# Modulation sums, the start and the first two units behind a norm, rearranged in a two-block transformer kernel

## The edit

At the start the first weights come in 16 pieces of one block each, block 0 first; ScalarE instead of VectorE copies x, TensorE adds up the squares, the root of the first norm is taken early, and VectorE splits the first unit's weights. The one-column products of blocks 2 to 4 stand in the stick stage, those of block 5 in the stage behind it, those of 6 to 11 in the three `down` stages of the first ffn (2 after each unit), which are unrolled. The ffn's sums end two units earlier. The first two units of a gemm stage behind a norm with shift run together: four products for each high part, then two for each low part; ScalarE makes the second unit's `whi` before the norm. In the norm ahead of a panel, the low parts are made between the tiles.

```diff
...
         steps[-1][1].after_stick = True
+        steps[-1][1].products = (0, [3])
+        steps.append(("mods", 1))
         ffn(0)
-        steps.append(("mods", 1))
+        downs = [st for k, st in steps if k == "gemm" and st.kind == "down" and st.rhs == "mid"]
+        for part, st in enumerate(downs):
+            st.products = (1, [2 * part, 2 * part + 1])
+        steps.append(("mods", 2))
         norm_step(lambda c: NA[:, 2 * DC + c:2 * DC + c + 1], lambda c: MOD[:, 48 + c:49 + c])
+        current_norm[0].for_panel = True
         od = a["od_w_in"][0]
...
+        for (kind, args), (_, st) in zip(steps, steps[1:]):
+            if kind == "norm":
+                st.joint = st.kind != "panel" and not norm_list[args[0]].raw
+                assert not st.joint or st.base % 2 == 0
...
+        def par_bank(t):
+            return bank[(0, 1, 3)[t]][:, 0:P]
+
         FIRST = 2
+
+        def sum_column(c, n=1):
+
+            t, o = (bank[6], 2 * P) if FIRST * DC <= c < 5 * DC else (bank[7], 0)
+            return t[:, o + c:o + c + n]
+
         first_sum = [zt(14, 2), zt(34, 2)]
-        ring_first = [zt(16 + 4 * j, 4) for j in range(4)]
+        ring_first = [zt(16 + 2 * j, 2) for j in range(8)]
+        first_order = [(0, k) for k in range(4)] + [bk for k in range(4) for bk in ((0, k + 4), (1, k))] + [(1, k) for k in range(4, DC)]
+        first_done = [max(i for i, (block, _) in enumerate(first_order) if block == b) + 1 for b in range(FIRST)]
         ada_parts = [dict(blocks=range(FIRST, 6), sums=[zt(2 * b, 2) for b in range(4)], ring=[TMP[:, 2 * j * S:(2 * j + 2) * S] for j in range(4)], before=0),
...
-            return range(16 * part + 16 * l // st.n, 16 * part + 16 * (l + 1) // st.n)
+            n = st.n - 2
+            return range(16 * part + 16 * min(l, n) // n, 16 * part + 16 * min(l + 1, n) // n)
...
+            def first_weights(i):
+                if i >= 8:
+                    sp.wait_ge(s_first, i - 7)
+                sp.dma_start(ring_first[i % 8], ada_source(*first_order[i])).then_inc(s_first_w[i % 8], 16)
+
+            for i in range(4):
+                first_weights(i)
             sp.dma_start(zt(6, 8).rearrange("p (b d) -> p b d", b=NB),
                          a["x"][0].rearrange("(b p) d -> p b d", p=P)).then_inc(s_x, 16)
-
-            for k in range(DC):
-                if k >= 4:
-                    sp.wait_ge(s_first, 2 * (k - 3))
-                sp.dma_start(ring_first[k % 4], ada_source(0, k, FIRST)).then_inc(s_adaw[k % 4], 16)
+            for i in range(4, FIRST * DC):
+                first_weights(i)
+            sp.dma_start(raw[0][:, :].rearrange("p (c n) -> p c n", n=P), stages[0].weights[0](0)).then_inc(w_raw[0], 16)
             sp.dma_start(Z[:, 0:N_MASK * P], a["masks"]).then_inc(s_masks, 16)
...
-            for c in range(DC):
-                pool.wait_ge(n_sq, past(c + 1))
-                pool.wait_ge(n_add, past(1 + c))
-                pool.tensor_tensor(sq_sum, sq_sum, squares[c % 2], ALU.add).then_inc(n_add, 1)
-
...
-                    split(next(s for k, s in steps[at_step:] if k == "gemm"), 0, 0)
                     ni, _, _, shift, _ = st
+                    if ni:
+                        split(next(s for k, s in steps[at_step:] if k == "gemm"), 0, 0)
                     for c in lows_of(ni)[0]:
...
                 hi, lo = {"h": (hhi, hlo), "y": (yhi, ylo), "mid": (mhi, mlo)}[st.rhs]
+                def first_two():
+
+                    u = st.base
+                    for par in range(2):
+                        pe.wait_ge(evac[par], past(u // 2))
+                    pe.wait_ge(s_whi, past(u + 2))
+                    pe.wait_ge(s_wlo, past(u + 2))
+                    for k in range(st.kc):
+                        ready(st, True, "hi", k)
+                        for par in range(2):
+                            for w in (whi, wlo):
+                                pe.matmul(G[par], w[par][:, k * P:(k + 1) * P], hi[:, k * S:(k + 1) * S], start=k == 0 and w is whi, stop=False)
+                    for k in range(st.kc):
+                        ready(st, True, "lo", k)
+                        for par in range(2):
+                            mm = pe.matmul(G[par], whi[par][:, k * P:(k + 1) * P], lo[:, k * S:(k + 1) * S], start=False, stop=k == st.kc - 1)
+                            if k == st.kc - 1:
+                                mm.then_inc(gemm, 1)
+
                 def do(this, before):
                     l, par, u, half = this
+                    if st.joint and l < 2:
+                        if l == 0:
+                            first_two()
+                        return
                     g = G[par]
                     first = isinstance(l, int) and l == 0
...
                     mm.then_inc(gemm, 1)
+                    if st.products:
+                        n = len(st.products[1])
+                        products(*st.products, first=n * (u - st.base), n=n)
                     if first and st.kind == "relu" and norm_fresh[0]:
                         norm_fresh[0] = False
                         pe.wait_ge(n_add, past((DC + 1) * st.norm.sum_index))
                         pe.matmul(bank[2], ones, sq_sum, start=True, stop=True).then_inc(n_ss, 1)
-                run_units(pe, st, do)
+                run_units(pe, st, do, unroll=st.products is not None or st.joint)
...
             pe.wait_ge(s_x, 16)
+
+            def first_square(c):
+
+                pe.wait_ge(n_sq, past(c + 1))
+                mm = pe.matmul(bank[2], ones, squares[c % 2], start=c == 0, stop=c == DC - 1)
+                mm.then_inc(n_add if c < DC - 1 else n_ss, 1)
+
+            pe.wait_ge(n_add, past(2))
             for c in range(DC):
                 if c >= 2:
                     pe.wait_ge(s_xc, c - 1)
+                    pe.wait_ge(n_sq, past(c - 1))
                 for b in range(NB):
                     mm = pe.transpose(bank[5 + c % 2][:, b * P:(b + 1) * P], Z[:, 6 * S + b * D + c * P:6 * S + b * D + (c + 1) * P], ident)
                 mm.then_inc(s_xt, 1)
+                if c:
+                    first_square(c - 1)
+            first_square(DC - 1)
             for t in range(PT_TILES):
                 pe.wait_ge(s_par[t], 16 * n_par[t])
-                pe.transpose(bank[t][:, 0:P], tmp[t][:, 0:P], ident).then_inc(s_pt, 1)
+                pe.transpose(par_bank(t), tmp[t][:, 0:P], ident).then_inc(s_pt, 1)
             def add_up(sums, block):
                 for t in range(DC):
                     c = block * DC + t
-                    mm = pe.matmul(bank[7][:, c:c + 1], sums[:, t * P:(t + 1) * P], ones[:, 0:1], start=True, stop=True)
+                    mm = pe.matmul(sum_column(c), sums[:, t * P:(t + 1) * P], ones[:, 0:1], start=True, stop=True)
                 mm.then_inc(s_red, 1)
-            pe.wait_ge(s_first, 2 * DC)
+            def products(part, blocks, first=0, n=None):
+
+                q = ada_parts[part]
+                for i in range(first, first + (n or DC * len(blocks))):
+                    b, t = blocks[i // DC], i % DC
+                    if t == 0 or i == first:
+                        pe.wait_ge(s_acc, past(q["before"] + DC * (b + 1)))
+                    c = q["blocks"][b] * DC + t
+                    mm = pe.matmul(sum_column(c), q["sums"][b][:, t * P:(t + 1) * P], ones[:, 0:1], start=True, stop=True)
+                    if t == DC - 1:
+                        mm.then_inc(s_red, 1)
+
             for b in range(FIRST):
+                pe.wait_ge(s_first, first_done[b])
                 add_up(first_sum[b], b)
-
-            def mods(part):
-                q = ada_parts[part]
-                if part == 0:
-                    pe.wait_ge(stk["output_low"], past(8))
-                pe.wait_ge(s_acc, past(q["before"] + DC * len(q["blocks"])))
-                for b, block in enumerate(q["blocks"]):
-                    add_up(q["sums"][b], block)
...
                             pe.wait_ge(e["output_low"], past(h - 1))
+                        if kt == 2 and par and i:
+                            products(0, [i - 1])
                         z = stick_z(par, kt)
...
+            def inverse_rms(si):
+                wide = sum(n.fresh and n not in token_norms and n.sum_index <= si for n in norm_list)
+                act.wait_ge(n_ss, past(si))
+                act.activation(squares[0], bank[2], ACT.Ln, bias=eps, scale=1.0 / D).then_inc(n_ln, 1)
+                act.wait_ge(n_ln, past(wide))
+                act.activation(rstd[:, :], squares[0], ACT.Exp, scale=-0.5).then_inc(n_rstd, 1)
+
             act.wait_ge(s_ct, 1)
             act.activation(small[:, 16:24], bank[4][:, 0:DC], ACT.Silu).then_inc(s_ini, 1)
             act.wait_ge(s_zero, 1)
             for t, dst, src in par_loads:
                 act.dma_start(dst, src).then_inc(s_par[t], 16)
             for c in range(DC):
-                act.wait_ge(s_xc, c + 1)
```

(101 more changed lines are left out.)

1 line of the change is left out of this document (removed).

## What the kernel has to compute

```python
m = silu(c) @ ada_w[layer] + ada_b[layer]      # 6 blocks of 1024 for each layer
sh1, sc1, g1, sh2, sc2, g2 = split(m, 6)
h = rms_norm(x, norm_mix_g[layer]) * (1 + sc1) + sh1
x = x + g1 * mix(h)                            # layer 0: RG-LRU and stick breaking; layer 1: window attention
h = rms_norm(x, norm_ffn_g[layer]) * (1 + sc2) + sh2
x = x + g2 * conv_ffn(h)
```

## The kernel as it stood

| | before |
|---|---|
| time, median of 3 | 3102.44 us |
| profiled execution: time | 3103.11 us |
| profiled execution: span | 3101.3 us |
| TensorE busy | 2920.3 us (94%) |
| VectorE / ScalarE / GpSimd busy | 1723.4 / 1222.7 / 1102.3 us |
| mean granted clock of TensorE | 0.968 of full |
| span from 0 to 66 us: TensorE busy, clock | 27.75 us, 0.66 |
| span from 700 to 765 us: TensorE busy, clock | 57.24 us, 0.82 |

### Its profile

One profiled execution on the slowest core, in us unless ns is written; L12 is line 12 of the kernel. 1 busy time (PEld: TensorE's weight loads), 2 busy tenths in 40 slices (PEclk: granted clock), 3 DMA queues, 4 the chain that ended last, 5 costly groups with the idle time before them and its releaser, 6 DMA issues. The chain is left out here.

```text
span 3101.3 us, 40139 instructions
## 1 busy us (share of the span) xinstructions
PE 2920.3 (94%) x13768; PEld 2384.2 (77%) x13768; DVE 1723.4 (56%) x2186; ACT 1222.7 (39%) x2059; POOL 1102.3 (36%) x483
## 2 busy tenths in 40 slices
PE   5989999998899999999889999999899999999999
PEld 3767778877677888887568888888787887788887
DVE  7575767474556463765854333575375726563333
ACT  2564432223554322343542222465445653332221
POOL 3411444443224444444224444444203440144443
PEclk7999999998999999999999999999899999999999
DMA  5244445452112333332013333223102320033332
GB/s 196 84 139 137 145 135 190 142 159 69 38 35 81 97 98 96 91 92 79 8 48 95 95 95 95 90 90 94 37 1 69 90 82 8 21 95 95 95 95 95
DMA packets 364858, 278.85 MB, mean 90 GB/s; under 512 B 13362, under 2 KB 320947, under 8 KB 363699
## 3 DMA queue, kind: packets, MB, share of 16 engines
q1 hardware_dynamic: 363472, 276.76, 29.1%
q10 hardware_dynamic: 1251, 0.33, 0.0%
HBM read 274.96 MB, written 2.10 MB: 89 GB/s over the span
## 5 line engine op out<-in xcount | busy, mean ns | idle before, releaser
L828 POOL TENSOR_TENSOR w_lo<-w_raw,w_hi 128x1024 fp32r<-128x1024 f32 (+1 forms) x424 | 1045.4, 2466 | 1811.9 <-ACT w_hi L1508 1810.9
L1508 ACT ACTIVATE w_hi<-w_raw 128x1024 fp32r<-128x1024 f32 (+1 forms) x424 | 445.6, 1051 | 1129.3 <-PE banks L1012 828.1
L960 PE MATMUL banks<-w_hi,h_hi 128*128 128x512 f32 x960 | 387.5, 404 | 10.5 <-ACT h_hi L1685 7.2
L963 PE MATMUL banks<-w_hi,h_lo 128*128 128x512 f32 x960 | 378.7, 394 | 3.7 <-DVE h_lo L511 3.7
L966 PE MATMUL banks<-w_lo,h_hi 128*128 128x512 f32 x960 | 379.4, 395 | 0.7 <-POOL w_lo L828 0.7
L1003 PE MATMUL banks<-h_hi,w_hi 128*128 128x512 f32 x1280 | 340.3, 394 | 10.0 <-ACT h_hi L1692 9.8
L1008 PE MATMUL banks<-h_lo,w_hi 128*128 128x512 f32 x1280 | 319.3, 390 | 1.6 <-DVE h_lo L511 1.5
L1003 PEld LDWEIGHTS banks<-h_hi,w_hi 128*128 128x128 f32 x1280 | 242.6, 190 | 66.1 <-issue 14.5
L1012 PE MATMUL banks<-h_hi,w_lo 128*128 128x512 f32 x1152 | 284.6, 389 | 0.0
L1008 PEld LDWEIGHTS banks<-h_lo,w_hi 128*128 128x128 f32 x1280 | 240.3, 188 | 55.0 <-DVE h_lo L511 5.5
L1012 PEld LDWEIGHTS banks<-h_hi,w_lo 128*128 128x128 f32 x1152 | 216.3, 188 | 44.9
(11 more groups left out here) (317 smaller groups left out, 4487.2 us busy)
## 6 DMA issues: line engine op xcount, KB each, us to landing
w_raw<-in_m_w_up SPq DMA_DIRECT2D x64, 512.0 KB, 3.9
w_raw<-in_m_w_down SPq DMA_DIRECT2D x64, 512.0 KB, 3.4
Z<-in_ada_w SPq DMA_DIRECT2D x48, 512.0 KB, 4.8
w_raw<-in_kv_w SPq DMA_DIRECT2D x48, 512.0 KB, 3.7
w_raw<-in_ffn_w_gate SPq DMA_DIRECT2D x44, 512.0 KB, 3.8
w_raw<-in_ffn_w_up SPq DMA_DIRECT2D x44, 512.0 KB, 3.8
tmp<-in_ada_w SPq DMA_DIRECT2D x32, 512.0 KB, 4.6
w_raw<-in_ffn_w_down SPq DMA_DIRECT2D x32, 512.0 KB, 3.4
```

Of the source, the lines that this page charges most:

```text
L828: pool.tensor_tensor(wlo[j][:, 0:n], raw[j][:, 0:n], whi[j][:, 0:n], ALU.subtract).then_inc(s_wlo, 1)
L960: pe.matmul(t, hh, wh, start=k == 0, stop=False)
L963: pe.matmul(t, hl, wh, start=False, stop=False)
L1508: act.activation(whi[par][:, 0:kc * P], raw[par][:, 0:kc * P], ACT.Copy).then_inc(s_whi, 1)
```

## A guess before measuring

The prediction took TensorE (94% busy) as the bound; start 16 us, modulation products net 5 and 5, panel norm about 3.5 and ffn norms 2 sum to 31.5 us, so about 3070 us, range 3057 to 3085.

## On the chip

The edit hardly moved the run time (-0.29%).

The changed kernel takes 3092.57 us, the median of 8 runs (3089.31 to 3095.15), against 3102.18 us for the kernel before on the same chip (8 runs, 3097.84 to 3103.82). The ratio is 0.9971, with a 95% interval of 0.9961 to 0.9982: faster by 9.6 us where 32 were forecast, and outside the range of 3057 to 3085 us. The profiled execution's span fell from 3101.3 to 3090.9 us, 10.4 us.

A forecast was written before the change was run, and what follows sets the result against it.

The forecast's parts named there:

- the interleaving ahead of the panels: Norm ahead of the panel stage: its first low part is waited for 3.7 us; interleaving gives back about 3.5.
- with both units together ... about 1 each: Behind the two ffn norms: the second unit ends near 352.8 instead of 353.7 us, about 1 us each, 2 for both.
- The start: Kernel start: sums and copies leave VectorE and GpSimd, the norm begins at about 38 instead of 54.3 us; 16 us off.
- the late split, holding back all first matmuls: Second unit's low part, split on GpSimd during VectorE's norm, delays first matmuls; with TensorE stalls 3112 us; slower 0.02.
- The products: One-column modulation products between stages, 96 passes and 64 behind the stick stage, move into dense stages: net 5 us each.
- The estimate of 0.11 us for a pass in a dense stage: One-column products inside dense stages: 0.11 us a pass at the high clock, against 0.218 at the start; 10.5 us.
- Partly in its gaps: The 64 passes behind the stick stage, 10.3 us, come back partly in that stage's gaps; net 5 us.

## Afterwards

### Why the prediction was wrong

**The main cause.** The change was 9.6 us faster instead of 32 in the main because of its joint first two units: behind a norm it runs the products of two units in turns, instead of one unit after the other. That was forecast to give 2 us and cost about 10, some 12 of the 21 us that are missing. With the joint units alone taken out of the changed kernel, it took 3080.67 us, a ratio of 0.9934 to the kernel before instead of 0.9971, 11.5 us better. In the trace the lead over the kernel before (how much earlier the same instruction starts) shrinks by 5.3 us in the first conv stage, 2.6 at the start of the first ffn and 2.0 over the second, and does not shrink there without the joint units. With the joint units alone put into the kernel before, that became slower, by a ratio of 1.0023 (1.0012 to 1.0034). About 5 more are missing at the interleaving ahead of the panels (low parts made between the norm's tiles), forecast to give 3.5 us, where 1.6 were lost.

**The step that failed: "with both units together ... about 1 each".** The forecast asked when the second unit ends, counted 1 us gained in each of the two ffns, and had no term for the first conv stage. The two units did end earlier, by more than forecast: in the second ffn they were done about 13 us behind the first matmul, where the forecast's own figures give 14.3. But then the third unit waited 1.0 us, and began 14.1 us behind the first matmul instead of 15.0; that this is the forecast's 0.9 is luck. Two things were left out.

The first is what the units behind them need. There are two weight buffers and two banks. One after the other, the first unit frees its buffer and bank while the second runs, and ScalarE, GpSimd and VectorE work beside it. Joint, both end together: the third unit waited 1.0 us for its high part, and in the second ffn the fourth waited 1.83 us, because its high part stood on ScalarE behind the first unit's silu, which waited for a conv on VectorE that began only when both units were done. The fourth unit began 21.6 us behind the first matmul instead of 20.4. With the first unit's 8 low products put ahead of the second's, so that it ended eight matmuls sooner, and nothing else altered, about 6.5 us came back (3086.41 us, ratio 0.9950) and the two ffn stages lost 0.8 and 0.2 us. The Trainium skill, in "TensorE: Matmul & The Clock Gate", section "Architectural detail: the array is 16× 32×32, not 1× 128×128", says that ScalarE and VectorE take their queues strictly in order. The trace agrees: the high part begins at 963.45, right behind the silu of 962.92.

The second is that the second unit's low part must be ready before the first matmul. At the start it is the last thing to come, and the first matmul stood 4.5 us behind the norm's first tile instead of 1.65. In the two ffn stages the split was done in time, but it ran beside the norm's first tile, and the first matmul came 2.3 us behind that. This is 2.9 and twice 0.6 us of the 9.9, about 4; the other 6 are the waits behind the joint units.

**The start held, and a third of it was given away.** Forecast 16 us; with the new start as the only change the kernel took 3089.18 us, a ratio of 0.9952, 14.9 us by the ratio and 16.5 by the medians. In the whole change the norm came at 39.99, 14.3 us earlier than before, where 38 was forecast, and 5.3 of these were gone behind the first conv stage. The prediction named the late split, holding back all first matmuls, as the way to a slower kernel, and left it out of the sum; it held back the first matmul much at the start and little in the ffn stages.

**The products: nearly as forecast where they stood, less in the time.** Forecast 10 us net. With them back in their old places the kernel took 3097.76 us, 3.7 us more by the ratios, whose intervals overlap; by the leads around the stages they are worth 4.8 and 4.4 us. The estimate of 0.11 us for a pass in a dense stage was near: four passes lengthen a unit by 0.50 us (0.125 each). "Partly in its gaps" was wrong for the stick stage: 48 passes there cost 6.8 us, 0.14 each, so nothing was hidden.

**The interleaving's sign was wrong.** Forecast 3.5 us gained. The wait for the first low part did fall, from 3.69 to 0.38 us, but the panel stage lost 1.6 us, and none with the interleaving taken out. Mixing the low parts in stretches the norm on ScalarE from 5.36 to 9.3 us (719.66 to 729.0), the second unit's weights wait behind it, and TensorE runs dry for 1.12 and 1.70 us in the middle of the first panel. Its matmuls then took 0.63 us again instead of 0.39, at a granted clock of 0.50, the lower of the two levels (1.2 GHz). With the interleaving kept and the products back in their old places, TensorE resumed at the same two points (11.1 and 13.6 us behind the norm's first tile), after 0.34 and 1.70 us, but the granted clock stayed at 1.00, and the stage lost only 0.2 us. So the weights' delay alone takes the whole forecast gain away, and the fall of the clock makes a loss of it; why the clock fell in one kernel and not in the other, no run shows.

**The sum.** In leads over the kernel before: start 14.3, less 9.9 for the joint units, less 1.6 for the interleaving, plus 4.0 (from 10.1 to 14.1) and 3.6 (from 11.5 to 15.1) for the products with their stages, makes 10.4 us, where the span fell by 10.4. That they are equal is luck: shifts of 1 to 2 us elsewhere (the window stage, the LRU's end, one panel of the second block) are in no term, and with 1.3 us behind the last tile they cancel.

### What to carry to other kernels

Running two units together pays only if what frees buffers for the units behind them is spread out as well: before joining, ask when the third and fourth unit get their weights and banks, not when the second ends. A wait that is shortened at one engine by reordering another's work is paid for by what stands next in that other queue; here the next unit's weights stood behind the stretched norm. One-column products moved into dense stages kept nearly their whole price here, so what is won is the drain, the hand-over and the lower clock that they had alone.

### What the runs showed of the hardware

A split on GpSimd and VectorE's norm held each other up, and not always the same one paid: in the kernel without joint units the split of 128x1024, begun among the norm's low parts, took 6.72 us (2.40 in the middle of a stage), and the low parts kept their 5.38 us; in the changed kernel the split, begun at 41.52 among the norm's first tiles, took 2.75, and the tile begun at 41.99 took 2.83 instead of 0.75. The Trainium skill, in "SBUF — State Buffer", section "Terms", says that VectorE and GpSimd share a pair of ports as a lock, held for a whole instruction; these rows agree that the two hold each other up, and show that either can be the one that pays.

An f32 product with one output column, shown as two passes, took 0.12 to 0.14 us a pass in dense work (16 passes in 1.92 us in the stick stage, granted clock 1.00), against 0.218 at the start of the kernel before, at a granted clock of 0.50. Alone, these products did not hold the clock: in the kernel before, the 96 passes behind the first ffn kept TensorE busy throughout, and took 0.11 us each at a granted clock of 1.00 up to about 719.5 us, then 0.21 at 0.50.
